# Order of the slot pair's sums and the background products on TensorE in a two-layer hybrid trunk

## What was changed

In PE's program, the loop over the 64 pairs of a tile calls the pair's sums first, then (at the first pair) the fold of the tile before, then the background up to this step. The other engines' programs are as they were.

```diff
             for k in range(TILES):
                 feed.upto(PHASE[k] - 1)
                 for i in range(PAIRS):
-                    feed.upto(PHASE[k] + i)
                     pair(k, i)
                     if k > 0 and i == 0:
                         fold_sides(k - 1)
+                    feed.upto(PHASE[k] + i)
             fold_sides(TILES - 1)
```

## The computation

```python
def peer_ffn(h, wq, subkeys, u_tab, v_tab):
    q = (hf @ wq).reshape(T, PEER_HEADS, 2, PEER_DKEY // 2)
    scores = jnp.einsum('thjd,hjkd->thjk', q, subkeys).astype(jnp.float32)
    top_s, top_i = lax.top_k(scores, PEER_TOPK)
...
    def block(args):
        xt, et, gt = args
        act = jax.nn.gelu(jnp.einsum('td,tkd->tk', xt, u_tab[et]).astype(jnp.float32))
        return jnp.einsum('tk,tkd->td', gt * act, v_tab[et].astype(jnp.float32))
...
for l in range(DEPTH):
    ...
    x = x + g1[:, None] * y                     # y: token mixer
    h = rms_norm(x, norm2_gain[l]) * (1.0 + sc2[:, None]) + sh2[:, None]
    x = x + g2[:, None] * peer_ffn(h, peer_wq[l], peer_subkeys[l], peer_u[l], peer_v[l])
```

## The kernel as it stood

| what | value |
| --- | --- |
| median of 3 runs | 3570.63 us (3559.11 to 3575.33) |
| profiled execution, its span | 3569.38 us, 3567.6 us |
| busy share PE, DVE, ACT, POOL | 67%, 64%, 41%, 32% |
| mean transfer rate over the span | 377 GB/s |
| chain that ended last, by engine | DMA 38%, PE 25%, DVE 24%, ACT 7% |
| one slot's dot product on DVE, L1461 | 1222 ns, 1024 times |
| GpSimd's waits for PE's sums (L471 for L756) | 1858.8 us |
| ScalarE's waits for VectorE's dots (L1023 for L1461) | 1428.3 us |

### Profiler output for the unedited kernel

The page is one execution under the profiler, slowest core; times in us unless marked ns, Lnnn a source line. Parts: engine busy times, 40 slices in busy tenths (PEclk is TensorE's granted clock), DMA queues, the critical chain, the costliest instruction groups (busy, mean ns, idle before and its releaser), DMA issues.

```text
span 3567.6 us, 44929 instructions
## 1 busy us (share of the span) xinstructions
PE 2389.6 (67%) x15458; PEld 1181.0 (33%) x15458; DVE 2298.5 (64%) x5871; ACT 1460.3 (41%) x4668; POOL 1152.7 (32%) x1028
## 2 busy tenths in 40 slices
PE   4664777677775758757667576775767577775555
PEld 2453324333341424414224232341434333441111
DVE  3238666786668547687366785578766786578554
ACT  2122454345533336334353244533454345533443
POOL 0002343234432224323243233433343334334443
PEclk8877988888896878978889788886898788987777
DMA  5636999999998989999999899998999999999998
GB/s 182 247 113 260 400 421 420 401 364 420 420 419 337 407 359 365 419 373 398 375 421 420 351 396 409 421 418 326 412 420 420 391 372 420 421 418 365 421 421 333
DMA packets 207241, 1344.63 MB, mean 377 GB/s; under 512 B 24445, under 2 KB 38781, under 8 KB 52390
## 3 DMA queue, kind: packets, MB, share of 16 engines
q0 software_dynamic: 147456, 1073.81, 73.7%
q1 hardware_dynamic: 59558, 267.97, 19.1%
HBM read 1331.44 MB, written 10.24 MB: 376 GB/s over the span
## 4 chain that ended last, share of the span: by engine, by line
DMA 38%; PE 25%; DVE 24%; ACT 7%; issue 4%; POOL 2%; SPq 0%; ACTq 0%; POOLq 0%; DVEq 0%
DMA ringbuf<-in_p_uv,IDX 25%; PE PS L756 11%; DVE ringbuf L1461 10%; DMA WB<-in_p_ada 5%; DMA WB<-in_p_wi 4%; PE PS L557 4%; PE PS L717 3%; DMA WB<-in_p_wq 2%; POOL ringbuf L471 2%; ACT v_th L1026 2%; DVE I L1368 2%; ACT DIAG L1038 2%; PE PS L499 2%; PE PS L689 1%; ACT v_w L1031 1%
## 5 line engine op out<-in xcount | busy, mean ns | idle before, releaser
L471 POOL DMA_INDIRECT ringbuf<-in_p_uv,IDX x1024 | 1152.5, 1126 | 2386.6 <-PE PS L756 1858.8
L756 PE MATMUL PS<-ringbuf,DIAG 64*64 64x512 f32 x8192 | 1298.0, 760 | 879.9 <-ACT DIAG L1038 838.9
L1461 DVE SCALAR_TENSOR_TENSOR ringbuf<-ringbuf,H 128x1024 f32<-128x1024 f32 x1024 | 1234.2, 1222 | 600.7 <-DMA ringbuf<-in_p_uv,IDX 597.5
L756 PEld LDWEIGHTS PS<-ringbuf,DIAG 64*64 64x64 f32 x8192 | 311.8, 158 | 1583.5 <-ACT DIAG L1038 1111.7
L1023 ACT ACTIVATE v_sq<-v_y 128x2 f32<-128x2 f32 x512 | 104.0, 203 | 1428.5 <-DVE ringbuf L1461 1428.3
L1031 ACT ACTIVATE v_w<-v_th,v_g 128x1 f32<-128x1 f32 x1024 | 340.5, 379 | 48.3 <-ACT v_th L1026 0.7
L1026 ACT ACTIVATE v_th<-v_sq,v_y 128x1 f32<-128x1 f32 x1024 | 340.5, 379 | 17.2
L1038 ACT ACTIVATE DIAG<-fold,v_w 128x64 f32<-128x64 f32 x1024 | 300.4, 340 | 16.6
L717 PEld LDWEIGHTS PS<-HT,WB 128*128 128x128 f32 x2048 | 252.3, 204 | 84.2 <-issue 50.4
L717 PE MATMUL PS<-HT,WB 128*128 128x128 f32 x2048 | 264.2, 291 | 19.6 <-DMA WB<-in_p_wq 18.7
L557 PE MATMUL PS<-WB,HT 128*128 128x256 f32 (+2 forms) x896 | 199.3, 380 | 45.7 <-DMA WB<-in_p_wi 37.8
(11 more groups left out here) (250 smaller groups left out, 2154.6 us busy)
## 6 DMA issues: line engine op xcount, KB each, us to landing
WB<-in_p_wq SPq DMA_DIRECT2D x64, 1024.0 KB, 11.9
WB<-in_p_ada SPq DMA_DIRECT2D x48, 1152.0 KB, 9.2
WB<-in_p_wi SPq DMA_DIRECT2D x40, 1024.0 KB, 9.8
WB<-in_p_wo SPq DMA_DIRECT2D x32, 1024.0 KB, 9.2
ringbuf<-in_p_uv,IDX POOLq DMA_INDIRECT x1024, 12.5
WB<-in_p_wi SPq DMA_DIRECT2D x16, 768.0 KB, 8.8
SKT<-in_p_sk SPq DMA_DIRECT2D x64, 128.0 KB, 8.2
WB<-in_p_uk SPq DMA_DIRECT2D x8, 960.0 KB, 5.7
```

Of the source, the lines that this page charges most:

```text
L471: pool.indirect_dma_start(out=ring[n % RING], out_offset=None, in_=table, in_offset=bass.IndirectOffsetOnAxis(ap=IDX[:, k % 2, s:s + 1], a ...
L756: mm = pe.matmul(PS[half:half + HALF, 2 * c + r, :], DIAG[r * HALF:(r + 1) * HALF, (n + q) % DIAGS, :], row[r * HALF:(r + 1) * HALF, D + c ...
L1461: dve.scalar_tensor_tensor(row, row, GELU_T, H2[:, k % 2, :], ALU.mult, ALU.mult, accum_out=Y[:, b, q:q + 1]).then_inc(dotted, 1)
```

## Measured

New time over old: 1.3154, so slower.

| what | before | after |
| --- | --- | --- |
| median of 3 runs | 3570.63 us | 4697.14 us (4684.37 to 4699.97) |
| ratio of the times, 95% interval | 1 | 1.3154 [1.3092, 1.3216] |
| span of the profiled execution | 3567.6 us | 4682.6 us |
| busy us PE, DVE, ACT | 2389.6, 2298.5, 1460.3 | 2777.2, 2271.5, 1466.1 |
| bytes moved, mean rate | 1344.63 MB, 377 GB/s | 1344.63 MB, 287 GB/s |

The work is the same: the same 44929 instructions and the same bytes. VectorE and ScalarE are busy as long as before; only PE's own busy time has grown.

A forecast was written before the change was run, and what follows sets the result against it. The prediction took transfers to bound the kernel where the change acts. Its terms of 43, 55, 18 and 30 us made 146 us a tile, 1020 us over seven tiles, less a tenth: 4480 us, range 4130 to 4820.

The forecast's parts named there:

- The main cause: In steps where an eviction waits: dots, weights, sums, product, eviction and next dots form one chain; about 8.7 us in attention.
- A queue that waits in order stops work that is ready: VectorE and ScalarE stand at their evictions until PE's product is done, and only then come the next dots; no separate size.
- The kernel leaves the transfers' bound: Attention, held by transfers at 421 GB/s and 5.1 us a step, becomes a chain of about 8.7 us a step.
- The rival: Sums first free ring slots up to 3.84 us earlier and transfers fill up: about 3480 us; chance of over 0.5% faster 0.03.
- Attention: Attention steps take about 8.7 us, 3.6 more than before, twelve times a tile: 43 us a tile.
- Output chunks: The four output chunks of a tile go from about 7 to 11.5 us each: 18 us a tile.
- Query chunks: Heavy steps with a query chunk take 13 to 15 us against 7.0, less what light steps recover: 55 us a tile.
- The other steps: Some 24 other steps with products lose about 1 to 2 us each: 30 us a tile.
- What lighter steps give back: Slots that land ahead let light steps run faster: a tenth taken off the 1020 us over seven tiles.

## Looking back

### Why the prediction was right on the time and uneven in its terms

**The main cause.** The change makes PE's background product of a step start after the pair's sums, while VectorE and ScalarE, which run their instructions in order, still read it in the same step, ahead of their next pair. Two dots, weights, sums, product and eviction become one chain. With PE's order as changed and the background of VectorE and ScalarE put one step later, the kernel took 3574.66 us against 3572.7 us before the change and 4697.14 us with the change alone; that run shows the cause. The prediction named this chain and forecast 4480 us.

**A queue that waits in order stops work that is ready: right.** In one attention step VectorE stood 6.62 us ahead of the row maximum, and the next dots began at once behind it, on slots already there. The Trainium skill ("TensorE: Matmul & The Clock Gate", "Architectural detail: the array is 16× 32×32, not 1× 128×128") calls the queues of ScalarE and VectorE strictly first in, first out; the trace agrees with this 6.62 us wait.

**The kernel leaves the transfers' bound: right.** Attention had moved 421 GB/s, and moved 226 after the change. The rival, that sums ahead of the products free places of the ring earlier and the transfers fill up (about 3480 us), did not come: GpSimd's waits for the sums rose from 1858.8 to 3097.2 us.

**Attention, 43 us a tile forecast, 61 measured.** The chain was forecast at 8.7 us a step against 5.1 and measured at 9.4 in one step: the logits began 3.62 us after the sums' start, where 1.95 to 3.17 us had been taken. Also, 15 pairs fall in the stage in each tile, not the 12 steps that were counted; the average over them went from 5.36 to 9.45 us.

**Output chunks, 18 forecast, 29 measured.** A step took 13.8 us instead of 11.5, and 6.4 instead of 7 before the change. The 13.8 us are 3.6 us from the sums' start to the product's, 4.7 for the product, 0.8 for the eviction, 2.4 for the dots and 2.3 for ScalarE. Sums and product had been costed at the higher clock.

**Query chunks, 55 forecast, 11 measured: this step failed.** The prediction put VectorE's dots and routing in series with the product, so that a step with one of the eight query products took 13 to 15 us against 7.0, and took off next to nothing for the steps between. Steps with a product went from 7.52 to 10.03 us on average, and the steps without one among them from 5.79 to 3.45 us. In most of these steps it is ScalarE that waits (7.84 us ahead of one eviction), and VectorE makes the next dots while PE is at the product. VectorE has a part too: once a tile its routing stands about 20 us ahead of the first scores, and its waits for scores rose from 35.2 to 190.8 us in all. With VectorE's background alone one step later, 51 of the 80 us lost in these chunks came back in seven tiles.

**The other steps, 30 forecast, 65 measured.** One to two us each was too little. The input and state-space stage alone lost 33 us a tile, and ScalarE's waits for PE's products of the input chunks rose from 79 to 280 us in all.

**What lighter steps give back, a tenth forecast.** Of whole stages only the stretch after the scores ran faster, by 63 us against 1168 us lost elsewhere, about one twentieth. With the new order in attention alone the kernel took 426 us more, about as much as the stage's own loss of 430 us, so hardly anything was given back.

**The sum.** 146 us a tile were forecast and 167 measured. The query term was 44 us a tile too large and hid most of the 64 us by which the others were too small, so 4480 us (4130 to 4820) was close to 4697.14 us partly by luck; the mechanism was right, its prices were not.

**PE's clock, not in the forecast, is a consequence and costs.** The sums' busy time grew from 1298.0 to 1627.9 us for the same 8192 instructions, 330 us beside the 1115 us by which the span grew. In attention 117 of the 430 us are longer sums. When further products filled part of PE's wait there, the sums lost 69 us and the kernel 70. The Trainium skill ("TensorE: Matmul & The Clock Gate", "What's actually happening") says that an idle array falls to 1.2 GHz and a busy one runs at 2.4 GHz; the trace agrees in the two levels, full and half, and in the direction: over attention in seven tiles the mean granted clock was 0.86 of full speed before, with PE busy 73% of the time, and 0.67 after, with 56%. The busy share alone does not order the runs: with the further products PE was busy 75% of that stage, and the clock came back only to 0.78. That all 330 us are on the chain is not shown; one stage was tried.

### What to carry to other kernels

When engines run one clock of steps in order, list for each step who makes a value and who reads it: let the maker run it ahead of the common work and the reader behind it, or let the reader lag a step. Moving one engine's half of a step without the others' can turn overlap into a chain, even where no instruction is added. Price it by stage and by the engine that waits: in the query chunks a wait on ScalarE left VectorE free to make the next dots, and in the output chunks one on VectorE held up the dots that feed everything. A wait on ScalarE is not free for that: with VectorE's wait taken away alone, the kernel was still 587 us slower than before the change.

### What the runs showed of the hardware that was not expected

The same sixteen instructions of a pair's sums took 1.95 us or 3.69 us, or something between; in the run with further products the mean granted clock over one of 1.95 us was 1.00 of full speed, and over one of 3.69 us 0.50. Of the 512 pairs 307 took under 2 us before the change and 97 after it, while PE's waits for the diagonals ahead of them grew from 838.9 to 1721.4 us; over 3.6 us took 95 and 254. In attention the average went from 2.45 to 3.57 us.

Filling PE's wait brought the clock back only in part. With further products in the wait PE was busy 86.51 of 108 us in one tile's attention, and the clock rose there only from 0.59 to 0.69, and the sums of the stage fell only to an average of 2.91 us. Ten of those products took 2.45 us in one step, at a granted clock of 1.00, and 4.45 us in another, at 0.53; at the lower clock they used up the wait. In 8 of the 77 steps they ended after the diagonals were ready and held the next sums up, by up to 0.9 us.
